# A hybrid DeltaNet and mixture-of-experts trunk: the block products of a triangular inverse, each split over two quadrants of the array

**Profile.** One profiled execution on the slowest core, in us unless ns is written; L12 is line 12 of the kernel. 1 busy time (PEld: TensorE's weight loads), 2 busy tenths in 40 slices (PEclk: granted clock), 3 DMA queues, 4 the chain that ended last, 5 costly groups with the idle time before them and its releaser, 6 DMA issues. The chain is left out here.

```text
span 3912.3 us, 51403 instructions
## 1 busy us (share of the span) xinstructions
PE 3725.2 (95%) x21247; PEld 2699.7 (69%) x21247; DVE 1073.1 (27%) x2476; ACT 867.1 (22%) x1963; POOL 574.3 (15%) x444
## 2 busy tenths in 40 slices
PE   7999999999789999999979999999996999999996
PEld 3667677654378888888847677675544888888884
DVE  3445444312511111111135354361125111111112
ACT  3433333112400000000043343340133000000001
POOL 0211111001122222222211111100011001110100
PEclk8999999999889999999989999999997999999998
DMA  6110101024357787877540101101423677777775
GB/s 237 57 51 23 60 29 43 21 73 156 135 192 268 254 280 255 282 258 261 181 128 24 60 29 38 55 19 33 145 103 116 237 276 251 273 246 259 252 276 182
DMA packets 336037, 598.19 MB, mean 153 GB/s; under 512 B 13960, under 2 KB 88942, under 8 KB 335824
## 3 DMA queue, kind: packets, MB, share of 16 engines
q1 hardware_dynamic: 320224, 553.99, 39.9%
q0 software_dynamic: 15744, 43.26, 5.0%
HBM read 544.78 MB, written 53.48 MB: 153 GB/s over the span
## 5 line engine op out<-in xcount | busy, mean ns | idle before, releaser
L1069 PE MATMUL ps<-area,ring 128*128 128x160 f32 x8192 | 1125.7, 300 | 5.1 <-DMA ring<-in_w_up_dram 5.1
L1069 PEld LDWEIGHTS ps<-area,ring 128*128 128x128 f32 x8192 | 1118.4, 191 | 12.0 <-issue 12.0
L629 PE MATMUL ps<-ring 128*128 128x512 f32 (+1 forms) x1440 | 540.3, 537 | 11.7 <-POOLq L353 11.7
L629 PEld LDWEIGHTS ps<-ring 128*128 128x128 f32 x1440 | 279.3, 196 | 272.8 <-issue 261.1
L1087 PE MATMUL ps<-ring,area 128*128 128x512 f32 x1024 | 447.9, 595 | 0.0
L1353 ACT ACTIVATE area<-ps 128x160 f32<-128x160 f32 x256 | 77.6, 303 | 1524.3 <-PE ps L1069 1524.3
L1771 DVE TENSOR_TENSOR area<-ps,area 128x160 f32<-128x160 f32 x256 | 83.1, 324 | 1049.6 <-ACT area L1353 1049.6
L1087 PEld LDWEIGHTS ps<-ring,area 128*128 128x128 f32 x1024 | 191.9, 190 | 234.4 <-issue 233.8
L962 PE MATMUL ps<-area,ring 128*128 128x512 f32 x600 | 273.1, 604 | 2.6 <-POOLq L353 2.6
L592 PE MATMUL ps<-cst,area 128*128 128x128 f32 (+1 forms) x1396 | 190.6, 286 | 83.2 <-DMA area<-xnorm,curi 18.7
L1898 POOL DMA_INDIRECT xres<-area,curi x64 | 102.3, 1599 | 1125.6 <-DVE area L1777 1080.0
(11 more groups left out here) (296 smaller groups left out, 3795.8 us busy)
## 6 DMA issues: line engine op xcount, KB each, us to landing
ring<-in_w_gate_dram SPq DMA_DIRECT2D x64, 2048.0 KB, 7.9
ring<-in_w_up_dram SPq DMA_DIRECT2D x64, 2048.0 KB, 12.8
ring<-in_w_down_dram SPq DMA_DIRECT2D x64, 2048.0 KB, 15.6
ring<-in_w_ada_dram SPq DMA_DIRECT2D x20, 2048.0 KB, 7.8
ring<-in_w_in_dram SPq DMA_DIRECT2D x48, 512.0 KB, 5.2
area<-xres SPq DMA_DIRECT2D x40, 512.0 KB, 5.1
xres<-area SPq DMA_DIRECT2D x23, 512.0 KB, 2.6
xnorm<-area SPq DMA_DIRECT2D x20, 512.0 KB, 2.9
```

The lines of the kernel that those rows point to most:

```text
L629: last = mm(dst[:, a:b], hw[:, j, k, :], hT[:, k, a:b], start=(k == 0), stop=(k == KT - 1))
L1069: last = mm(ps[:, at:at + CAP], slot(2 * half + i)[:, k, P * (m % 4):P * (m % 4) + P], xeT[b][:, k, :], start=(k == 0), stop=(k == KT - 1))
```

**Starting point.**

| | us |
|---|---|
| median of 3 runs | 3914.59 (3910.02 to 3918.01) |
| span of the profiled execution | 3912.3 |
| TensorE busy (matmul) | 3725.2 (95%) |
| TensorE busy (weight load) | 2699.7 (69%) |
| VectorE busy | 1073.1 (27%) |
| ScalarE busy | 867.1 (22%) |
| GpSimd busy | 574.3 (15%) |
| L765, 800 matmuls | 101.2 |
| L778, 800 matmuls | 95.8 |

**Task.**

```python
    kb = k * beta[..., None]
    lmat = jnp.where(strict, jnp.einsum('bhcik,bhcjk->bhcij', kb, k) * decay, 0.0)
    amat = lmat + jnp.eye(DN_CHUNK, dtype=lmat.dtype)
    rhs = jnp.concatenate([v * beta[..., None], kb * jnp.exp(gc)[..., None]], axis=-1)
    sol = lax.linalg.triangular_solve(amat, rhs, left_side=True, lower=True, unit_diagonal=True)
    u, w = sol[..., :dv], sol[..., dv:]
...
    def step(s, xs):
        u_c, w_c, qd_c, qk_c, kd_c, gl_c = xs
        v_new = u_c - jnp.einsum('bhik,bhkv->bhiv', w_c, s)
        o = jnp.einsum('bhik,bhkv->bhiv', qd_c, s) + jnp.einsum('bhij,bhjv->bhiv', qk_c, v_new)
        s = s * gl_c[..., None, None] + jnp.einsum('bhik,bhiv->bhkv', kd_c, v_new)
        return s, o
```

**Change tried.** In levels 2 to 32 each product of L765 and of L778 is replaced by two: rows and columns 0 to 63 of both operands give quarter 0 to 63 of the output, and rows and columns 64 to 127 give quarter 64 to 127. The two use different rows and different columns of the array. The quarters off the diagonal are no longer written; what stood in PSUM there is still copied and transposed, and masked away by the merges. Level 64, the copies, the transposes, the merges and all waits stay.

```diff
             view = pair_of[:, 0, a:b, :]
             return bass.AP(view.tensor, view.offset, [view.ap[0], (2 * s, (b - a) * P // (2 * s)), (N + s, 2), (1, s)])
+
+        HALVES = [slice(0, 64), slice(64, P)]
+
+        def half_both_ways(pair_of, cc, s, half):
+
+            view = pair_of[half, 0, cc, half]
+            return bass.AP(view.tensor, view.offset, [view.ap[0], (2 * s, 64 // (2 * s)), (N + s, 2), (1, s)])
 
         def blocks(ap, s):
             return ap.rearrange("p c n -> p (c n)").rearrange("p (a h n) -> p a h n", h=2, n=s)
@@ -762,8 +769,10 @@
                             else:
                                 pe.wait_ge(u_merged, 3 * i + g + 1)
                             for cc in range(a, b):
-                                last = mm(chunks(PROD[g])[:, cc - a], LM[:, cc],
-                                          both_ways(U, cc, cc + 1, s) if i else U2[:, cc], start=True, stop=True)
+                                for half in HALVES:
+                                    last = mm(chunks(PROD[g])[half, cc - a, half], LM[half, cc, half],
+                                              half_both_ways(U, cc, s, half) if i else U2[half, cc, half],
+                                              start=True, stop=True)
                             last.then_inc(prod_ps, 1)
                         if i == 0:
                             z_fill(3)
@@ -775,8 +784,10 @@
                             else:
                                 pe.wait_ge(d_merged, 3 * i + g + 1)
                             for cc in range(a, b):
-                                last = mm(chunks(BACK[g])[:, cc - a], PP[:, cc],
-                                          both_ways(DD, cc, cc + 1, s) if i else D2[:, cc], start=True, stop=True)
+                                for half in HALVES:
+                                    last = mm(chunks(BACK[g])[half, cc - a, half], PP[half, cc, half],
+                                              half_both_ways(DD, cc, s, half) if i else D2[half, cc, half],
+                                              start=True, stop=True)
                             last.then_inc(back_ps, 1)
                         if i == 0:
                             z_fill(len(z_steps))
```

**Outcome.** Change in run time: -1.6%.

The changed kernel takes 3851.57 us (median of 4 runs, 3849.41 to 3860.86) against 3916.3 for the kernel before (4 runs, 3910.02 to 3919.46): a ratio of 0.9838, 95% interval 0.9824 to 0.9853, so 63 us less (the medians are 65 us apart).

What follows compares the result with a forecast made beforehand. TensorE was taken to bound the changed levels: 1.3 us less per level over 40 levels is 52 us, less 0.1 us per level for changing the array's division, 48 us, so 3866 us, range 3835 to 3928.

Steps and rivals of the forecast that it cites:

- What bounds the levels: In the changed levels, TensorE was claimed as the bound, busy 6.26 of 6.45 us from one level to the next.
- strongest other side: Loads stay serial; two division changes per level drain 0.25 us each, 20 us more, 3935 us; chance of slower 0.17.
- Loads side by side or one after the other: Weight loads of a product's two parts: serial gives 0.24 us a product, side by side near 0.12, held likelier.
- the better case: Parts sharing neither rows nor columns load side by side: near 0.12 us a product, up to 2.4 us per level.
- The path through a level: First set's product, copy, product, copy, transposes, merge: 3.4 us; with hand-overs and queueing 5.15 us per level instead of 6.45.
- queueing between the sets: Sets queueing at ScalarE and VectorE within a level, included in the estimated 5.15 us without a size of its own.
- six hand-overs of 0.1: Six hand-overs along the first set's path through a level, estimated at 0.1 us each.
- The cost of changing the array's division: Changing the array's division in each level, estimated at 0.1 us per level, lowering the gain from 52 to 48 us.
- the small figure for the changes: The estimated 0.1 us per level for changing the array's division, taken off the gain over 40 levels.

**Why the prediction was right, and which of its terms were off.**

**The main cause.** The kernel gained 63 us because a product in two parts takes 0.12 us of TensorE instead of 0.22, and it does so because the two parts sit in different column halves and run side by side, each at one instruction per 0.058 us. With twenty products per level this is 2.1 us of TensorE time in each of 40 levels. Three runs show it. With every small product issued twice, TensorE's time was about that of the kernel before and none of the gain was left (3935.87 us for 3851.57, 84 us or 2.1 us per level). With the same doubled instructions grouped by part instead of alternating, the kernel took 4034.33 us, 94 to 98 us more for nothing but the order. With both parts over all 128 rows and only their columns apart, it took 3853.94 us, the changed kernel's time.

**What bounds the levels: right.** The prediction took TensorE as the bound, busy for 6.26 of 6.45 us in a level. Both product pieces shrank by 0.87 and 0.76 us and the level by 1.58, to 4.87, of which TensorE is busy for 4.65. The time was forecast as 3866 us with a range of 3835 to 3928, and was 3851.57. The strongest other side that the prediction gave, 3935 us, lay outside that range.

**Loads side by side or one after the other: right in outcome, wrong in what it hangs on.** The prediction read the 0.06 us per instruction of a product behind level 64, with 64 weight columns on alternating column halves, as the pace of weight loads, and gave the better case (0.12 us a product) to parts that share neither rows nor columns. But the matmuls of that product have 128 moving columns, and the trace of the kernel before shows them starting in pairs: at 203.604 and 203.610 us, then at 203.713 and 203.720. So two column halves that share all rows ran side by side there already. One part takes 0.11 us for such an instruction, and two parts give 0.06 on average. With 64 moving columns too, a part takes 0.058 and two give 0.03. That the rows are separate adds nothing: with rows shared the pace was 0.03 too. The Trainium skill, TensorE: Matmul & The Clock Gate, Part 3 on packing small matmuls, under what overlaps and what doesn't, ties the overlap of a weight load with a matmul in flight to a different row group; under the mechanism, the same part also allows it for a load into the background weight buffer. The run with shared rows and separate column halves kept the pace of 0.03 us per load and matmul, so a difference in rows wasn't needed here, and the measurement decides. The Trainium skill, TensorEngine Tiling (Array Packing), under Key Properties, says that different tiles can load weights and multiply in parallel; both the changed kernel and the run with shared rows agree, with 0.03 us.

**The path through a level: right in kind, too long.** The prediction estimated 5.15 us from product, copy, product, copy, transposes and merge of the first set, with queueing between the sets. Its terms for the path, 3.4 us and six hand-overs of 0.1, make 4.0 us; the other 1.2 us or so was queueing that nothing was given for, and that is the term that was too large. The level came to 4.87. It is the sum of TensorE's own three pieces (1.46 + 1.48 + 1.93 us), with short waits in them. The LM products take 1.63 us where an unbroken piece takes 1.38, since the third set waits for VectorE's merge (0.17 us), and the PP products take 1.54, since ScalarE needs 1.54 us for its three copies in a row, and the third set's products need the last one. These waits are some 0.4 us per level, where such a wait cost the kernel before 0.1 (2.50 us for LM against 2.40 for PP). The 0.3 us more of waiting and some 0.3 us for the changes of division are about what is missing between 2.1 us and the 1.58 gained.

**The cost of changing the array's division: under-sized by three times.** The prediction counted 0.1 us per level, 4 us in all, and held 0.25 us for each change, 0.5 per level, as its strongest other side. One added quarter-sized product per level in the kernel before, 0.11 us of work on one part, cost 0.39 us in one level of the middle (6.84 for 6.45 us), 0.42 on average, and 17 to 28 us in all: about 0.3 us per pair of changes, 12 us over 40 levels. That is about half of the 18 to 31 us by which the kernel with every small product issued twice was slower than before (its level was 6.73 us for 6.45); part of the rest is the pace, 2.50 us for ten doubled products where ten whole ones took 2.40. The changes also bear on why splitting only the products with LM gained 20 us and splitting those with PP as well another 43: they are paid once per level in either case, but for a head's first level, where both split means paying twice. The Trainium skill, TensorEngine Tiling (Array Packing), Key Properties, says that a change of tiling mode drains the engine; the trace agrees in that starts stand further apart at a change, 0.20 us from the last whole instruction to the first small one (0.11 between whole ones) and 0.15 us from the last small one to the transposes' first. Whether the array is empty in between isn't shown, as the profile models the ends of matmuls. The change ahead of a level's first products shows next to no cost in the levels after the first: TensorE waits 0.17 us for the merge there, and did for 0.19 before.

**How the terms met.** The prediction counted 1.2 us gained per level after the changes of division, 48 us in all. The levels gave 1.49 us on average (41.37 us for the five levels of the first head before, 33.94 after), 59 us over eight heads. So 11 of the 15 us by which the kernel was faster than forecast lie in the levels: the queueing estimate was too long, and the small figure for the changes hid part of that. The spacing of the heads says 58 us; what the profiles show beyond that lies between the layers, where the change does nothing, and isn't explained.

**What to carry to other kernels.**

Where TensorE is the bound and block structure leaves half of a matrix product unused, compute the two diagonal quarters as products in different column halves and alternate between the halves instruction by instruction: grouped by half, the same doubled instructions cost 94 to 98 us more. Count the changes between whole and divided array, about 0.3 us per pair here, and divide neighbouring products together: splitting one of two neighbours gained 20 us, splitting both 63. Then look for the engine that a faster TensorE runs into, here VectorE's merges and ScalarE's copies in a row, before the arithmetic saving is counted in full.

**What the runs showed of the hardware that was not expected.**

- Column halves alone make the weight loads overlap. With 128 rows, 64 weight columns and 64 moving columns, alternating halves, load and matmul kept a pace of 0.03 us; the row split brought nothing beside it (3853.94 against 3851.57 us). A row split with shared columns wasn't run.
- One part keeps a step of 0.058 us with 64 columns, alone or beside the other: two parts start 0.007 us apart, pair after pair. Where a group on one part meets a group on the other, about three instructions of each run side by side. So short groups (8 and 4 instructions) lost less than half of the gain: 29 of 63 us.
- A single quarter-sized product between whole ones costs 0.39 us in a level, more than three times its own 0.11 us.
